# Both halves of the third expert matrix in the three-term form, block registers at the head of a round, and gathers that skip padded rows

**Profiler page.** One profiled execution on the slowest core, in us unless ns is written; L12 is line 12 of the kernel. 1 busy time (PEld: TensorE's weight loads), 2 busy tenths in 40 slices (PEclk: granted clock), 3 DMA queues, 4 the chain that ended last, 5 costly groups with the idle time before them and its releaser, 6 DMA issues.

```text
span 2512.1 us, 40959 instructions
## 1 busy us (share of the span) xinstructions
PE 2318.1 (92%) x10592; PEld 1751.7 (70%) x10593; DVE 1446.1 (58%) x2224; ACT 1311.5 (52%) x2086; POOL 505.5 (20%) x487
## 2 busy tenths in 40 slices
PE   5899999999999989989898699999999999999993
PEld 4777888997777767864474376677777777776772
DVE  6567311115555551452446377687787877876775
ACT  5158311126666662101411276677777777776774
POOL 0000000000000000100000044344444444444443
PEclk8999999999999999999969899999999999999996
DMA  6111122210111114581131289978799899999996
GB/s 265 44 51 36 57 69 76 68 34 26 51 43 37 52 48 182 185 291 67 74 125 42 94 293 329 377 197 263 229 311 314 271 281 336 283 310 368 286 294 195
DMA packets 175274, 436.67 MB, mean 174 GB/s; under 512 B 11825, under 2 KB 100042, under 8 KB 157530
## 3 DMA queue, kind: packets, MB, share of 16 engines
q1 hardware_dynamic: 134842, 277.42, 29.8%
q0 software_dynamic: 40144, 158.12, 22.8%
q10 hardware_dynamic: 208, 0.07, 0.0%
HBM read 356.63 MB, written 79.46 MB: 174 GB/s over the span
## 4 chain that ended last, share of the span: by engine, by line
PE 68%; DMA 10%; DVE 7%; issue 6%; ACTq 4%; ACT 3%; DVEq 2%; SPq 0%; POOL 0%; POOLq 0%
PE PS L767 15%; PE PS L769 15%; PE PS L768 15%; DMA W<-in_w_e_dram 7%; PE PS L986 4%; PE PS L1130 3%; PE PS L890 3%; PE PS L940 3%; DMA moe_sum_dram<-yo,sidx 2%; PE PS L1037 2%; ACTq L525 2%; PE PS L1103 2%; ACTq L521 1%; PE PS L918 1%; DVE W13l L1796 1%
## 5 line engine op out<-in xcount | busy, mean ns | idle before, releaser
L1796 DVE TENSOR_TENSOR W13l<-W,W13h 128x1024 fp32r<-128x1024 f32 x408 | 487.1, 1219 | 64.6 <-ACT W13h L1434 63.5
L1434 ACT ACTIVATE W13h<-W 128x1024 fp32r x408 | 419.0, 1054 | 53.5 <-DMA W<-in_w_e_dram 47.0
L767 PE MATMUL PS<-W13h,xTh 128*128 128x512 f32 x808 | 328.5, 407 | 50.1 <-DVE xTl L1796 49.1
L767 PE MATMUL PS<-hH,Wh 128*128 128x512 f32 x768 | 317.5, 413 | 9.0 <-DVE Wl L1572 6.6
L769 PE MATMUL PS<-W13h,xTl 128*128 128x512 f32 x808 | 320.1, 396 | 0.0
L768 PE MATMUL PS<-W13l,xTh 128*128 128x512 f32 x808 | 318.7, 394 | 0.0
L769 PE MATMUL PS<-hH,Wl 128*128 128x512 f32 x768 | 301.9, 393 | 0.0
L768 PE MATMUL PS<-hL,Wh 128*128 128x512 f32 x768 | 301.5, 393 | 0.0
L767 PEld LDWEIGHTS PS<-W13h,xTh 128*128 128x128 f32 x808 | 154.6, 191 | 90.4 <-issue 61.3
L1572 DVE TENSOR_TENSOR Wl<-Wraw,Wh 128x1024 fp32r<-128x1024 f32 x64 | 78.0, 1222 | 241.4 <-ACT Wh L1174 241.0
L728 POOL DMA_INDIRECT moe_sum_dram<-yo,sidx x101 | 184.7, 1829 | 158.4 <-DMA moe_sum_dram<-yo,sidx 58.4
(11 more groups left out here) (324 smaller groups left out, 4112.8 us busy)
## 6 DMA issues: line engine op xcount, KB each, us to landing
W<-in_w_e_dram SPq DMA_DIRECT2D x192, 1024.0 KB, 9.1
Wraw<-in_w_in_dram SPq DMA_DIRECT2D x56, 512.0 KB, 3.7
AW<-in_w_ada_dram POOLq DMA_DIRECT2D x8, 2048.0 KB, 13.4
AW<-in_w_ada_dram SPq DMA_DIRECT2D x8, 1024.0 KB, 19.6
XS<-in_x_dram SPq DMA_DIRECT2D x4, 1024.0 KB, 8.3
Wraw<-in_w_proj_rnn_dram SPq DMA_DIRECT2D x8, 512.0 KB, 3.9
gated_dram<-gateT POOLq DMA_DIRECT2D x8, 512.0 KB, 3.7
heads_hi_dram<-oTh POOLq DMA_DIRECT2D x8, 512.0 KB, 2.9
```

Source lines behind the costliest of these rows:

```text
L767: pe.matmul(dst, lh, rh, start=first, stop=False)
L1434: act.activation(W13h[:, b, :, 2 * c:2 * c + 2, :], W13[:, ds(par, 1), :, 2 * c:2 * c + 2, :].rearrange("p o w k n -> p (o w) k n"), ACT.C ...
L1796: dve.tensor_tensor(out_, whole, exact.bitcast(fp32), ALU.subtract).then_inc(s, 1)
```

**Starting point.**

| what | value |
|---|---|
| median of 3 runs | 2514.89 us (2512.49 to 2517.57) |
| the profiled execution's own time | 2513.78 us |
| its span | 2512.1 us |
| TensorE busy in the span | 2318.1 us (92%) |
| VectorE busy | 1446.1 us (58%) |
| ScalarE busy | 1311.5 us (52%) |
| blocks (count of the `W2l` instruction) | 101 |
| stretch 1700 to 1800 us: TensorE / VectorE / ScalarE busy | 99.22 / 79.80 / 76.59 us |
| same stretch: granted TensorE clock, DMA busy share | 1.00, 0.86 |
| stretch 2200 to 2300 us: TensorE / VectorE / ScalarE busy | 94.35 / 73.23 / 72.04 us |
| same stretch: granted TensorE clock, DMA busy share | 0.98, 0.99 |

**Task.**

```python
def body(acc, blk):
    tok, wt, e = blk                       # 128 slots of one expert; padded slots have tok = T
    xb = x_pad[tok]                        # 128 x 1024
    hb = jax.nn.silu(xb @ w1_e[e]) * (xb @ w3_e[e])     # 128 x 256
    yb = (hb @ w2_e[e]) * wt[:, None].astype(xb.dtype)  # 128 x 1024
    return acc.at[tok].add(yb.astype(acc.dtype)), None
```

**Modification.**

`W2` is now split in both halves, so there are two `W2h` copies on ScalarE and two `W2l` subtractions on VectorE in each round, and `down` has twelve matmuls of one kind; the hidden values are split in one instruction over both halves. TensorE loads no expert register in a round any more. The order on ScalarE and on VectorE is a new one: each prepares chunk 0 of the next up weights before the gate and the hidden product, chunk 1 after it, then the rows, then chunks 2 and 3. The gathers of all blocks but the first two have a bounds check, by which padded rows (their index is 1024 or more) are left out. The loop is one pair of rounds shorter, with that pair written out behind it. Some tensors have new places, and one early Sqrt on ScalarE is gone.

```diff
-                pool.indirect_dma_start(xg[:, b, :], None, h2d, bass.IndirectOffsetOnAxis(idxb[:, b:b + 1], 0))\
+                skip = {} if first else dict(bounds_check=T - 1, oob_is_err=False)
+                pool.indirect_dma_start(xg[:, b, :], None, h2d, bass.IndirectOffsetOnAxis(idxb[:, b:b + 1], 0), **skip)\
                     .then_inc(s_rows_gathered[b], 16)
...
             def block_down(g):
-                par = expert_raw(pe, g)
                 hold(pe, s_hl, g + 1)
-                hold(pe, s_w2l, g + 1)
+                hold(pe, s_w2l, FT * g + FT)
                 hold(pe, ro["ya"], g + 1)
                 for half in range(2):
                     n = slice(half * HALF, (half + 1) * HALF)
-                    split(PS[:, 4 + half, :], hTh[:, :], hTl[:, :], W2h[:, n], W2l[:, n], True, False)
-                    last = pe.matmul(PS[:, 4 + half, :], hTf[:, :],
-                                     W2[:, ds(par, 1), 1, n].rearrange("p o n -> p (o n)"), start=False, stop=True)
+                    for f in range(FT):
+                        last = split(PS[:, 4 + half, :], hTh[:, f, :], hTl[:, f, :], W2h[:, f, n], W2l[:, f, n],
+                                     f == 0, f == FT - 1)
                 last.then_inc(ro["dn"], 1)
...
-                act.activation(W2h[:, :], W2[:, ds(par, 1), 0, :].rearrange("p o n -> p (o n)"), ACT.Copy)\
-                    .then_inc(s_w2h, 1)
+                for f in range(FT):
+                    act.activation(W2h[:, f, :], W2[:, ds(par, 1), f, :].rearrange("p o n -> p (o n)"), ACT.Copy)\
+                        .then_inc(s_w2h, 1)
...
             def hidden_exact(g):
                 hold(act, ro["hT"], g + 1)
-                act.activation(hTf[:, :], PS[:, 6, P:2 * P], ACT.Copy).then_inc(s_hh, 1)
-                act.activation(hTh[:, :], PS[:, 6, 0:P], ACT.Copy).then_inc(s_hh, 1)
+                act.activation(hTh[:, :, :].rearrange("p f n -> p (f n)"), PS[:, 6, 0:FE], ACT.Copy).then_inc(s_hh, 1)
...
+            def round_(g, b, more=True, after=True):
+
+
+                down = regs(g)
+                here = expert_raw(act, g + 1) if more else None
+                up_ = regs(g + 2) if more and after else None
+                gate_block(g, b)
+                if more:
+                    up_exact((here, None), 1 - b, [1])
+                    rows_exact(g + 1)
+                    up_exact((here, None), 1 - b, [2, 3])
+                hidden_exact(g)
+                down_exact(down, g)
+                outputs(g - 1, 1 - b, 16 * g)
+                if up_ is not None:
+                    up_exact(up_, b, [0], g + 1)
+
...
-            def tail(g, b, more=True):
-
-
-                down, here = regs(g), expert_raw(act, g + 1)
-                up_ = regs(g + 2) if more else None
-                gate_block(g, b)
-                rows_exact(g + 1)
-                up_exact((here, None), 1 - b, [3])
-                hidden_exact(g)
-                down_exact(down, g)
-                if more:
-                    up_exact(up_, b, [0], g + 1)
-
-                outputs(g - 1, 1 - b, 16 * g)
-                if more:
-                    up_exact(up_, b, [1, 2])
-
...
+            def round_(g, j, more=True):
+
+                down = expert_raw(dve, g - 1)
+                hidden_rest(g - 1)
+                down_rest(down, g - 1)
+                if more:
+                    up_ = expert_raw(dve, g + 1)
+                    up_rest(up_, g + 1, j, [0])
+                hidden_block(g, 1 - j)
+                if more:
+                    up_rest(up_, g + 1, j, [1])
+                    rows_rest(g + 1, j)
+                    up_rest(up_, g + 1, j, [2, 3])
...
-            with dve.Fori(0, np_) as i:
+            with dve.Fori(0, np1) as i:
                 for j in range(2):
-                    g = 2 * i + j + 1
-                    down, up_ = expert_raw(dve, g - 1), expert_raw(dve, g + 1)
-                    hidden_rest(g - 1)
-                    down_rest(down, g - 1)
-                    up_rest(up_, g + 1, j, range(2))
-                    hidden_block(g, 1 - j)
-                    rows_rest(g + 1, j)
-                    up_rest(up_, g + 1, j, range(2, 4))
...
+                    round_(2 * i + j + 1, j)
```

More of the change, by code:

```diff
@@ L105, in layer @@
         junk = at("junk", TMP + 32, [P, D])
-        ROWS = at("ROWS", TMP, [P, 4, D])
+        ROWS = at("ROWS", TMP, [P, 3, D])
+        ROW3 = at("ROW3", 198, [P, D])
         dg = at("dg", TMP + 32, [P, 2, KT, P])
@@ L114, in layer @@
         W2 = at("W2", 96, [P, 2, FT, D])
-        W2h = at("W2h", TMP, [P, D], f32r)
-        W2l = at("W2l", TMP + 8, [P, D], f32r)
+        W2h = at("W2h", TMP, [P, FT, D], f32r)
+        W2l = at("W2l", TMP + 8, [P, FT, D], f32r)
         xTh = at("xTh", TMP + 24.5, [P, KT, P], f32r)
@@ L120, in layer @@
         hbr = at("hbr", TMP + 41.5, [P, FE])
-        hTh = at("hTh", TMP + 42.5, [P, P], f32r)
-        hTf = at("hTf", TMP + 42.5 + .5, [P, P])
+        hTh = at("hTh", TMP + 42.5, [P, FT, P], f32r)
+        hTl = at("hTl", TMP + 43.5, [P, FT, P], f32r)
         W2s = at("W2s", 112, [P, FT, D])
@@ L199, in layer @@
         small_at[0] = int((CON + 2) * 256)
-        tri = small("tri", P)
+        tri = at("tri", TMP + 44.5, [P, P])
         tokT = small("tokT", P + 8, i32)
@@ L203, in layer @@
         ioP = small("ioP", 1)
-        io128 = small("io128", P)
-        io129 = small("io129", P)
+        io128 = at("io128", TMP + 31.5, [P, P])
+        io129 = at("io129", TMP + 32, [P, P])
         toff = small("toff", 1)
@@ L233, in layer @@
         sidx = small("sidx", 2, i32)
-        tbrow = small("tbrow", 4 * P, i32, parts=1)
-        hTl = nc.alloc_sbuf_tensor_at("hTl", [P, P], f32r, offset=small_at[0] * 4 + base)
-        assert small_at[0] / 256 + 1 <= CON + 10
+        tbrow = at("tbrow", TMP + 46, [1, 4 * P], i32)
+        assert small_at[0] / 256 <= CON + 6
         PS = ctx.enter_context(nc.psum_tensor("PS", [P, 8, HALF], fp32))
@@ L614, in next_down @@
                 last = blocks_to(e)
-                hold(sp, s_w2l, last)
-                hold(sp, ro["dn"], last + 1)
+                hold(sp, s_w2l, FT * last)
                 expert_down(e + 2, b)
@@ L636, in _ @@
             for b in range(2):
-                hold(sp, s_rows_gathered[b], 16 * pairs_n + 32)
+                hold(sp, s_rows_gathered[b], 16 * pairs_n + 16)
         @block.gpsimd
@@ L713, in _, with gather @@
             for b in range(2):
-                pool.dma_start(acc[T + HD * b:T + HD * (b + 1), :], ROWS[HD * b:HD * (b + 1), 3, :])\
+                pool.dma_start(acc[T + HD * b:T + HD * (b + 1), :], ROW3[HD * b:HD * (b + 1), :])\
                     .then_inc(ro["st"], 16)
-            def gather(g, b):
+            def gather(g, b, first=False):
                 lq(pool.tensor_copy(idxb[:, b:b + 1], tokT[:, ds(g, 1)]))
-                pool.indirect_dma_start(xg[:, b, :], None, h2d, bass.IndirectOffsetOnAxis(idxb[:, b:b + 1], 0))\
+                skip = {} if first else dict(bounds_check=T - 1, oob_is_err=False)
+                pool.indirect_dma_start(xg[:, b, :], None, h2d, bass.IndirectOffsetOnAxis(idxb[:, b:b + 1], 0), **skip)\
                     .then_inc(s_rows_gathered[b], 16)
@@ L734, in _ @@
             pool.wait_ge(s_blocks_loaded, 1)
-            np_ = pool.value_load(pendi[0:1, NE:NE + 1], min_val=1, max_val=NBLK // 2 - 1)
+            np1 = pool.value_load(pendi[0:1, NE + 1:NE + 2], min_val=1, max_val=NBLK // 2 - 2)
             lq = Link(pool, s_index_step, 0, 4)
             for b in range(2):
-                gather(b, b)
+                gather(b, b, True)
             for b in range(2):
@@ L747, in _ @@
             lq.start, lq.n = 4, 0
-            with pool.Fori(0, np_) as i:
+            with pool.Fori(0, np1) as i:
                 lq.at(i)
@@ L755, in _ @@
                     add(g - 1, j, (2 * i + j) * 16 + 32)
-            lq.i = np_
+            lq.i = np1
             lq.n = 0
-            add(2 * np_, 0, 32 * np_ + 32)
+            add(2 * np1, 0, 32 * np1 + 32)
+            add(2 * np1 + 1, 1, 32 * np1 + 48)
+            add(2 * np1 + 2, 0, 32 * np1 + 64)
             for t in BY_POOL:
                 pool.wait_ge(s_sum_loaded[t // 2], 32)
-                pool.tensor_tensor(FG[:, t, :], FS[:, t, :], ROWS[:, 3, :], ALU.mult).then_inc(s_scaled, 1)
+                pool.tensor_tensor(FG[:, t, :], FS[:, t, :], ROW3[:, :], ALU.mult).then_inc(s_scaled, 1)
         def split(dst, lh, ll, rh, rl, first, last):
@@ L1096, in _ @@
             pe.wait_ge(s_blocks_loaded, 1)
-            np_ = pe.value_load(pendi[0:1, NE:NE + 1], min_val=1, max_val=NBLK // 2 - 1)
+            np1 = pe.value_load(pendi[0:1, NE + 1:NE + 2], min_val=1, max_val=NBLK // 2 - 2)
             def turn_rows(g, b, xg_round):
@@ L1136, in _ @@
             turn_rows(1, 1, 16)
-            with pe.Fori(0, np_) as i:
+            with pe.Fori(0, np1) as i:
```

(75 more changed lines are left out.)

**After the run.** Slower: a run takes 2.2% more time than it did.

The changed kernel takes 2571.2 us (median of 4 runs, 2566.03 to 2576.34) against 2514.84 us for the kernel before: a ratio of 1.022, with a 95% interval of 1.0202 to 1.0238. It is 56 us slower.

A forecast was written before the change was run, and what follows sets the result against it. TensorE paced the kernel before; now the chain through chunk 1 to the up product would. 4.9 plus 5.55 us makes 10.45 a round; 0.77 us over 101 rounds is 78, counted as 45: 2560 us, range 2500 to 2605.

The forecast's parts named there:

- TensorE about 0.4 us shorter in a round: In routed blocks, three split matmuls at some 0.7 us replace a float32 matmul of about a microsecond, saving about 0.4 us.
- VectorE's added work is not the bound: VectorE's busy time grows from about 7.8 to 9.2 us a round, below the predicted round of 10.45 us.
- a floor, 9.2 to 9.3 us: Opposite case: VectorE's busy time, about 9.3 us a round, alone bounds; kernel near 2490 us; chance of faster 0.20.
- The chain of 4.9 us, and so a round of 10.45: From turning of rows to up product: 4.9 us in place of 4.13; with the up product's 5.55 us, 10.45 a round.
- The gate's start: In the chain, turning of rows to gate on ScalarE: 0.38 to 1.1 us, taken as 0.65.
- the handovers: Waits between engines along the chain from turning to up product, estimated at 0.3 us together.
- 78 us, of which other waits and the smaller gathers would take 33: 0.77 us more over 101 rounds is 78 us; already stretched rounds and shorter gathers reduce it to 45 us.
- Start, end and the Sqrt: Kernel's start and end and the Sqrt change: effect near a microsecond or two.
- the total of 45 us: Whole kernel: 45 us counted as the net loss, predicted time 2560 us; chance of slower 0.72.

**Why the prediction was right.**

**The main cause.** The changed kernel is slower because weight chunk 1 was put between the gate and the turned rows, on both engines, into the chain on which the next up product waits. With chunk 1 alone put back ahead of the gate, and everything else of the change kept, the kernel took 2499 us: 72 us less than the changed kernel, and 16 us less than the kernel before. In all rounds, the time from the gate to the end of the rows' rest rose from 2.89 to 4.06 us with the change and fell back to 2.91 us in that run.

**TensorE about 0.4 us shorter in a round, by split products in place of the float32 one.** Right: the shortest rounds were 9.68 us before and 9.33 us in the run with chunk 1 ahead, 0.35 us less. In the chain of the kernel before, the two passes of a float32 matmul took 0.86 us, where three split ones take 0.23 us each, and a round has two such places. In the changed kernel this saving lies hidden in the wait for the rows.

**VectorE's added work is not the bound.** Right. With the third matrix back in its old form and the new order kept, VectorE had 78.5 us less work in 600 us, and the kernel took 2592 us, 20 us more than the changed one, with undisturbed rounds at 10.25 us. The busy time that the prediction gave as a floor, 9.2 to 9.3 us, was put too high: VectorE was busy 8.96 us of an undisturbed round of 10.21. That the shortest rounds with chunk 1 ahead lasted 9.33 us is a coincidence with that figure, as VectorE was busy for 8.61 us of such a round and TensorE for all of it: TensorE ends them.

**The chain of 4.9 us, and so a round of 10.45.** This chain runs from the turning of the rows over the gate, chunk 1's copy, its subtraction and the rest of the rows to the up product. The mechanism was right and the size 0.24 us too large: undisturbed, 4.67 us passed from the turning to the up product, and the round lasted 10.21. The term that was off is the gate's start. It was put at 0.65 us after the turning, from rounds of before in which it came at 0.38 to 1.1; in undisturbed rounds of the changed kernel it came at 0.29, 0.36 us less. Instructions of one engine also overlap a little (the copy starts 0.28 us after a gate of 0.38 us, the rows' rest 1.15 us after a subtraction of 1.23 us), which takes off another 0.2 us. Against that the handovers, put at 0.3 us, measured 0.62: 0.23 us from the end of chunk 1's copy to its subtraction and 0.39 us from the end of the rows' rest to the up product.

**78 us, of which other waits and the smaller gathers would take 33.** The loss per round, times 101, was put at 78 us and cut by 33 to 45. That came near the measured 56, but this step was wrong in its two parts. First, 9.68 us was only every second undisturbed round before; the others lasted about 9.92, with the gate 1.11 us after the turning. The undisturbed difference is therefore 10.21 - 9.80 = 0.41 us, some 41 us, not 78. Second, the disturbed rounds took nothing off, they added: with the spare time gone, a late gate moves the up product one to one. Before, the rows' rest ended on average 0.59 us ahead of the up product; the changed kernel has 0.40 us, which is the bare handover. The mean loss is 0.61 us a round. Part of it is the clock, which fell in eight late rounds where it had fallen in five, some 6 us. And the shorter gathers gave back nothing: with all padded rows gathered again, and no bounds check, the kernel took 2570 us. So the total of 45 us came near the measured one because two errors, one of each sign, nearly cancelled, and that is luck; the chain behind the loss is not.

**What the prediction left out: the register loads.** Seven of them stand ahead of the gate on ScalarE, at 0.62 us each, 4.3 us. The new order leaves one chunk copy ahead of them where there were two, so when weights are late the loads follow in the open. With the loads alone spread over the round the kernel took 2526 us, 45 us less than the changed one. Rounds over 11 us fell from 17 to 6. This does not add to the 72 us of chunk 1: both edits together took 2494 us. Moving chunk 1 ahead also puts the second copy back over the loads, so those 72 us hold some of the loads' share. How much can't be said from these runs. That the chunk costs time by itself is seen in the run with the loads spread: its gate comes at 0.37 us on average, and its undisturbed rounds still last 10.2 us.

**Start, end and the Sqrt.** The end was right: from the last matmul to the end of the span passed 40.1 us before and 41.4 us after. The start gained more than the microsecond or two allowed for it: the second round of blocks lasted 12.78 us in place of 17.49.

By the Trainium skill's "Perfetto Trace Analysis", section on the DVE / Act engine instruction, the sequencer is free for the next instruction once it has pushed one into the wait queue. The trace agrees: the first load began at 1936.71, while ScalarE's copy of chunk 0 ran from 1936.27 to 1937.33. And 4.3 us of loads in the queue cost the undisturbed gate nothing, as it came 0.29 us after the turning with all seven loads ahead of it, and they cost 3.75 us when the copy before them was late.

**What to carry to other kernels.**

When an engine runs in order, ask what stands between the last input of the pacing engine and the instruction that waits for it, and keep all work that could be done earlier out of there. The same instructions in another order were worth 72 us here, while an added 1.2 us subtraction in each round cost nothing where it had room. Measure the slack over several rounds, not in the best one, for a delay costs nothing while there is slack and all of itself when there is none. Count register loads too, and put them behind as much work already handed to the engine as they take. Two edits that each gain need not add up, for the second may only move the time into another wait.

**What the hardware showed that was not expected.**

- A register load from on-chip memory took ScalarE's queue 0.62 us, seven in a row 4.3 us. Spreading them gained 45 us in one order and lost 21 us in the other, where three of them had a single copy of 1.06 us as cover and ScalarE stood still for 1.41 us.
- Leaving 21 MB of padded rows out of the gathers (157.01 MB to 135.92 MB in that queue) moved the time by less than 1 us, though the DMA engines were busy for 76 to 89% of the time from 1700 to 2300 us.
- Once the compute engines needed only about 10.1 us for a round on average, the DMA adds into HBM made up 36.4% of the chain that ended last, from 1600 to 2300 us, and ScalarE waited 30.0 us for them, which it did not in the kernel before.
- In a round in which TensorE had stood still for 1.25 and 2.75 us, the granted clock fell to 0.50 about a microsecond after it went on, and a matmul took 0.63 us in place of 0.39. One late round thus cost another 1.6 us behind its wait.
